# Inverse DFT of a long convolution, split into even and odd outputs

## What was changed

With w' = pi - w, cos(w't) is cos(wt) for even t and -cos(wt) for odd t, and the sines take the opposite signs. So the forward stage now adds and subtracts the two products of a chunk (Xe = Yr + Yr', Ze = Yi - Yi', Xo = Yr - Yr', Zo = Yi + Yi'), and the inverse sums run over 8 frequency chunks in place of 16, once for even and once for odd outputs. The four products themselves stay in f32 scratch tiles. A step of the inverse stage makes 512 outputs (256 even, 256 odd) in one bank with 32 matmuls; the projections and the tail still go by 256 outputs, and the tail's last product is written in two pieces with a stride of 2. The inverse constants are four matrices of half the size in total.

```diff
--- before.py
+++ after.py
@@ -175,14 +175,13 @@
     c["cof"] = fwd2_layout(np.cos(np.outer(2 * mm + 1, w_lo)))
     c["sef"] = fwd2_layout(np.sin(np.outer(2 * mm, w_lo)))
     c["sof"] = fwd2_layout(np.sin(np.outer(2 * mm + 1, w_lo)))
-    w_store = np.concatenate([w_lo, np.pi - w_lo])
-    tt = np.arange(L, dtype=np.float64)
-
-    def inv_layout(M):
-        return _bf(M.reshape(16, 128, 8, 256).transpose(2, 1, 0, 3).reshape(8, 128, 4096))
-
-    c["csi"] = inv_layout(np.cos(np.outer(w_store, tt)))
-    c["ssi"] = inv_layout(np.sin(np.outer(w_store, tt)))
+    def inv2_layout(M):
+        return _bf(M.reshape(8, 128, 4, 256).transpose(2, 1, 0, 3).reshape(4, 128, 2048))
+
+    c["cei"] = inv2_layout(np.cos(np.outer(w_lo, 2 * mm)))
+    c["sei"] = inv2_layout(np.sin(np.outer(w_lo, 2 * mm)))
+    c["coi"] = inv2_layout(np.cos(np.outer(w_lo, 2 * mm + 1)))
+    c["soi"] = inv2_layout(np.sin(np.outer(w_lo, 2 * mm + 1)))
     c["ident"] = _bf(np.eye(128))
     tl = np.linspace(0.0, 1.0, L, dtype=np.float32)[:, None]
     bands = 16
...
@@ -466,8 +467,10 @@
         kE = KA[:, 0:8192].rearrange("p (a c) -> p a c", a=16)
         kO = KA[:, 8192:16384].rearrange("p (a c) -> p a c", a=16)
         uT = UT[:, :].rearrange("p (a c) -> p a c", a=16)
-        Yr = YA[:, 0:8192].rearrange("p (a c) -> p a c", a=16)
-        Yi = YA[:, 8192:16384].rearrange("p (a c) -> p a c", a=16)
+        Xe = YA[:, 0:4096].rearrange("p (a c) -> p a c", a=8)
+        Ze = YA[:, 4096:8192].rearrange("p (a c) -> p a c", a=8)
+        Xo = YA[:, 8192:12288].rearrange("p (a c) -> p a c", a=8)
+        Zo = YA[:, 12288:16384].rearrange("p (a c) -> p a c", a=8)
 
         def tmf(i):
             return TM[:, i * 1024:(i + 1) * 1024].bitcast(F32)
@@ -784,17 +787,21 @@
                 tt("dve", T[5][0], T[5][1], ('T', 5), ('P', 6), ALU.subtract)
                 tt("dve", T[8][0], T[8][1], ('T', 6), ('T', 2), ALU.mult)
                 tt("dve", T[9][0], T[9][1], ('T', 7), ('T', 3), ALU.mult)
-                tt("dve", Yr[:, fc, :], ("YA", "Yr", fc), ('T', 8), ('T', 9), ALU.subtract)
+                tt("dve", T[8][0], T[8][1], ('T', 8), ('T', 9), ALU.subtract)
                 tt("dve", T[3][0], T[3][1], ('T', 6), ('T', 3), ALU.mult)
                 tt("dve", T[2][0], T[2][1], ('T', 7), ('T', 2), ALU.mult)
-                tt("dve", Yi[:, fc, :], ("YA", "Yi", fc), ('T', 3), ('T', 2), ALU.add)
+                tt("dve", T[3][0], T[3][1], ('T', 3), ('T', 2), ALU.add)
                 tt("pool", T[10][0], T[10][1], ('T', 4), ('T', 0), ALU.mult)
                 tt("pool", T[11][0], T[11][1], ('T', 5), ('T', 1), ALU.mult)
-                tt("pool", Yr[:, 8 + fc, :], ("YA", "Yr", 8 + fc), ('T', 10), ('T', 11), ALU.subtract)
+                tt("pool", T[10][0], T[10][1], ('T', 10), ('T', 11), ALU.subtract)
                 tt("pool", T[1][0], T[1][1], ('T', 4), ('T', 1), ALU.mult)
                 tt("pool", T[0][0], T[0][1], ('T', 5), ('T', 0), ALU.mult)
-                tt("pool", Yi[:, 8 + fc, :], ("YA", "Yi", 8 + fc), ('T', 1), ('T', 0), ALU.add)
-            YALL = [("YA", "Yr", fc) for fc in range(16)] + [("YA", "Yi", fc) for fc in range(16)]
+                tt("pool", T[1][0], T[1][1], ('T', 1), ('T', 0), ALU.add)
+                tt("dve", Xe[:, fc, :], ("YA", "Xe", fc), ('T', 8), ('T', 10), ALU.add)
+                tt("dve", Ze[:, fc, :], ("YA", "Ze", fc), ('T', 3), ('T', 1), ALU.subtract)
+                tt("pool", Xo[:, fc, :], ("YA", "Xo", fc), ('T', 8), ('T', 10), ALU.subtract)
+                tt("pool", Zo[:, fc, :], ("YA", "Zo", fc), ('T', 3), ('T', 1), ALU.add)
+            YALL = [("YA", n, fc) for n in ("Xe", "Ze", "Xo", "Zo") for fc in range(8)]
             if stage == 5 and h == 0:
                 dbg_dump(YA[:, :], 16384, YALL)
             S.recycle("TM")
@@ -813,46 +820,70 @@
             if h == 1 and stage >= 7:
                 slab_issue_upto(3)
             step = 0
-            for tb in range(8):
-                sl = tb % 2
-                csI = KA[:, sl * 8192: sl * 8192 + 4096]
-                ssI = KA[:, sl * 8192 + 4096: (sl + 1) * 8192]
-                S.dma("sp", [(csI, csi_d[tb]), (ssI, ssi_d[tb])], writes=[("KA", "inv", sl)])
-                csI3 = csI.rearrange("p (a t) -> p a t", a=16)
-                ssI3 = ssI.rearrange("p (a t) -> p a t", a=16)
-                t0 = tb * 256
+            sub = 0
+            for tb5 in range(4):
+                sl = tb5 % 2
+                base = sl * 8192
+                islabs = []
+                for mi, src in enumerate((cei_d, sei_d, coi_d, soi_d)):
+                    ap = KA[:, base + mi * 2048: base + (mi + 1) * 2048]
+                    islabs.append(ap.rearrange("p (a t) -> p a t", a=8))
+                S.dma("sp", [(KA[:, base + mi * 2048: base + (mi + 1) * 2048], src[tb5])
+                             for mi, src in enumerate((cei_d, sei_d, coi_d, soi_d))], writes=[("KA", "inv", sl)])
                 for cc in range(4):
                     gc = 4 * h + cc
                     p = step % 2
                     step += 1
-                    by, bx, bz = 3 * p, 3 * p + 1, 3 * p + 2
-
-                    def slot(i):
-                        return TM[:, i * 544:(i + 1) * 544].bitcast(F32)
-                    pb0, a0, sz, gg = slot(p), slot(2 + p)[:, 0:256], slot(4 + p)[:, 0:256], slot(6 + p)[:, 0:256]
-                    k0, ka0, ksz, kgg = (("TM", n, p) for n in ("pb0", "a0", "sz", "gg"))
-                    pairs = [(Yr[:, fc, cc * 128:(cc + 1) * 128], csI3[:, fc, :]) for fc in range(16)] + \
-                            [(Yi[:, fc, cc * 128:(cc + 1) * 128], ssI3[:, fc, :]) for fc in range(16)]
-                    S.op("pe", mm_group(bank(by)[:, 0:256], pairs), reads=YALL + [("KA", "inv", sl)],
-                         writes=[("PS", by)])
-                    proj_conv_in(bx, wx0, kwx0, cc, gc, tb, pb0, k0)
-                    S.op("pe", mm_group(bank(bz)[:, 0:256],
-                                        [(wz[:, j, cc * 128:(cc + 1) * 128], hT[:, j, t0:t0 + 256]) for j in range(8)]),
-                         reads=HTALL + [kwz], writes=[("PS", bz)])
-
-                    def f(e, sz=sz, bz=bz, gc=gc):
-                        return e.activation(out=sz, in_=bank(bz)[:, 0:256], func=AF.Silu,
-                                            bias=bin_sb[:, 24 + gc:25 + gc], scale=1.0)
-                    S.op("act", f, reads=[("PS", bz), ("SM", "params")], writes=[ksz])
-                    conv_steps(pb0, k0, a0, ka0, gc)
-
-                    def f(e, gg=gg, a0=a0, sz=sz):
-                        return e.tensor_tensor(out=gg, in0=a0, in1=sz, op=ALU.mult)
-                    S.op("pool", f, reads=[ka0, ksz], writes=[kgg])
-
-                    def f(e, by=by, gg=gg, gc=gc, t0=t0):
-                        return e.tensor_tensor(out=yh[:, gc, t0:t0 + 256], in0=bank(by)[:, 0:256], in1=gg, op=ALU.mult)
-                    S.op("dve", f, reads=[("PS", by), kgg], writes=[("YH", "c", gc)])
+                    by = p
+                    cs = slice(cc * 128, (cc + 1) * 128)
+
+                    def f(e, by=by, cs=cs, islabs=islabs):
+                        last = None
+                        for half_, (xa, za, ci, si) in enumerate(((Xe, Ze, 0, 1), (Xo, Zo, 2, 3))):
+                            o = bank(by)[:, half_ * 256:(half_ + 1) * 256]
+                            n_ = 16
+                            i_ = 0
+                            for fc in range(8):
+                                for src, mi in ((xa, ci), (za, si)):
+                                    last = e.matmul(o, lhsT=src[:, fc, cs], rhs=islabs[mi][:, fc, :],
+                                                    start=(i_ == 0), stop=(i_ == n_ - 1))
+                                    i_ += 1
+                        return last
+                    S.op("pe", f, reads=YALL + [("KA", "inv", sl)], writes=[("PS", by)])
+                    for sb_ in range(2):
+                        tb = 2 * tb5 + sb_
+                        t0 = tb * 256
+                        q = sub % 2
+                        sub += 1
+                        bx, bz = 2 + q, 4 + q
+
+                        def slot(i):
+                            return TM[:, i * 544:(i + 1) * 544].bitcast(F32)
+                        pb0, a0, sz, gg = slot(q), slot(2 + q)[:, 0:256], slot(4 + q)[:, 0:256], slot(6 + q)[:, 0:256]
+                        k0, ka0, ksz, kgg = (("TM", n, q) for n in ("pb0", "a0", "sz", "gg"))
+                        proj_conv_in(bx, wx0, kwx0, cc, gc, tb, pb0, k0)
+                        S.op("pe", mm_group(bank(bz)[:, 0:256],
+                                            [(wz[:, j, cs], hT[:, j, t0:t0 + 256]) for j in range(8)]),
+                             reads=HTALL + [kwz], writes=[("PS", bz)])
+
+                        def f(e, sz=sz, bz=bz, gc=gc):
+                            return e.activation(out=sz, in_=bank(bz)[:, 0:256], func=AF.Silu,
```

(24 more changed lines are left out.)

## The program it belongs to

```python
def bidir_long_conv(u, k_fwd, k_bwd, d_skip):      # u: (8, 2048, 1024)
    n = 2 * L
    k_two = jnp.concatenate([k_fwd.at[0].add(k_bwd[0]), zeros, k_bwd[1:][::-1]])
    y = jnp.fft.irfft(jnp.fft.rfft(u, n=n, axis=1) * jnp.fft.rfft(k_two, n=n, axis=0), n=n, axis=1)[:, :L]
    return y + u * d_skip

def reference(x, ...):
    h = rms_norm(x, g_norm)
    proj = h @ w_in + b_in                          # 1024 -> 8192 columns
    x0, x1, v = short_conv(proj[..., :3072])        # 3 taps
    v = bidir_long_conv(v * x1, k_fwd, k_bwd, hyena_d)
    out_h = (v * x0 * silu(hy_z)) @ w_hyena_out
    out_p = (pool_mixer(pl_in) * silu(pl_z)) @ w_pool_out
    merged = gates[0] * out_h + gates[1] * out_p
    return rms_norm(x + merged @ w_out, g_final)
```

## Baseline

| | |
|---|---|
| time, two runs | 1508.42 and 1666.31 us (median 1587.37) |
| profiled execution: time, span of its slowest core | 1505.11 us, 1503.1 us |
| spans of the 8 cores | 1487.7 to 1503.1 us |
| busy: TensorE, its weight loads, VectorE | 1302.6, 733.3, 632.2 us |
| busy: ScalarE, GpSimd | 404.7, 329.9 us |
| chain that ended last | PE 73%, DVE 9%, POOL 5%, issue 4%, ACT 4%, DMA 3% |
| inverse matmuls (all steps, both halves) | 2048 of 128x256, busy 243.1 us |

### One profiled run, no edit

One profiled execution on the slowest core, in us unless ns is written; L12 is line 12 of the kernel. 1 busy time (PEld: TensorE's weight loads), 2 busy tenths in 40 slices (PEclk: granted clock), 3 DMA queues, 4 the chain that ended last, 5 costly groups with the idle time before them and its releaser, 6 DMA issues.

```text
span 1503.1 us, 20223 instructions; the slowest of 8 cores (1487.7 to 1503.1 us)
## 1 busy us (share of the span) xinstructions
PE 1302.6 (87%) x7168; PEld 733.3 (49%) x7240; DVE 632.2 (42%) x793; ACT 404.7 (27%) x684; POOL 329.9 (22%) x262
## 2 busy tenths in 40 slices
PE   1359987987499998988999659999999999999997
PEld 0123443433288884343344348888444455444433
DVE  1574455999222223355799712222111002312246
ACT  4422352111022222144111012222121344321133
POOL 0000022655211111012454601111000103633300
PEclk9999999999599996599788669999999999999999
DMA  8112001223522325000212592220240700241257
GB/s 248 36 15 42 1 0 43 59 72 100 93 91 80 114 78 84 1 0 15 57 56 71 128 124 114 113 113 5 42 53 4 88 12 1 29 70 20 38 184 264
DMA packets 47322, 103.59 MB, mean 69 GB/s; under 512 B 4183, under 2 KB 27735, under 8 KB 43095
## 3 DMA queue, kind: packets, MB, share of 16 engines
q1 hardware_dynamic: 23256, 78.71, 16.1%
q0 software_dynamic: 23968, 23.59, 12.3%
HBM read 117.50 MB, written 8.39 MB: 84 GB/s over the span
## 4 chain that ended last, share of the span: by engine, by line
PE 73%; DVE 9%; POOL 5%; issue 4%; ACT 4%; DMA 3%; SPq 0%; DVEq 0%; POOLq 0%; ACTq 0%
PE ps L318 72%; DVE s_TM L648 4%; DMA s_UT<-w_in 3%; POOL s_YA L663 2%; PE ps L942 1%; POOL s_YH L992 1%; ACT s_TM L643 1%; DVE s_TM L638 1%; POOL s_TM L762 1%; ACT s_TM L982 1%; ACT s_TM L341 1%; DVE s_TM L762 1%; DVE s_TM L767 1%; DVE s_DF L424 1%; ACT s_DF L409 1%
## 5 line engine op out<-in xcount | busy, mean ns | idle before, releaser
L318 PE MATMUL ps<-s_KA,s_YA 128*128 128x256 bf16 x2048 | 243.1, 279 | 25.7 <-DVE s_YA L762 25.7
L318 PEld LDWEIGHTS ps<-s_KA,s_YA 128*128 128x128 bf16 x2048 | 204.9, 100 | 54.6 <-issue 26.7
L488 DVE SCALAR_TENSOR_TENSOR s_TM<-s_TM,s_cw 128x256 f32<-128x256 f32 x128 | 62.0, 484 | 229.2 <-ACT s_TM L483 222.5
L318 PE MATMUL ps<-s_HT,s_UT 128*128 128x256 bf16 (+2 forms) x1024 | 127.2, 277 | 30.8 <-DMA s_UT<-w_in 30.8
L318 PE MATMUL ps<-s_YH,s_DF 128*128 128x512 bf16 x500 | 121.2, 383 | 7.7 <-DVE s_YH L854 4.4
L318 PE MATMUL ps<-s_HT,s_YA 128*128 128x512 bf16 x500 | 117.2, 393 | 11.8 <-ACT s_DF L630 10.7
L318 PEld LDWEIGHTS ps<-s_HT,s_UT 128*128 128x128 bf16 x1024 | 100.9, 99 | 46.6 <-issue 32.2
L318 PE MATMUL ps<-s_KA,s_DF 128*128 128x512 bf16 x438 | 111.7, 416 | 12.0 <-DVE s_TM L767 10.3
L850 POOL TENSOR_TENSOR s_TM<-s_TM 128x256 f32<-128x256 f32 x64 | 46.5, 726 | 336.7 <-DVE s_TM L488 336.7
L318 PE MATMUL ps<-s_w4h,s_h3T 64*128 64x512 f32 x128 | 109.9, 1059 | 9.5 <-DVE s_w4h L568 9.5
L318 PE MATMUL ps<-s_UT,s_DF 128*128 128x512 bf16 x440 | 109.0, 408 | 0.6
(11 more groups left out here) (107 smaller groups left out, 1541.2 us busy)
## 6 DMA issues: line engine op xcount, KB each, us to landing
s_KA<-csi SPq DMA_DIRECT2D x16, 1024.0 KB, 6.5
s_KA<-ssi SPq DMA_DIRECT2D x16, 1024.0 KB, 9.6
s_KA<-x SPq DMA_DIRECT2D x24, 512.0 KB, 6.2
out<-s_YH SPq DMA_DIRECT2D x16, 512.0 KB, 5.4
s_DF<-w_in POOLq DMA_DIRECT2D x5, 1024.0 KB, 13.2
s_YA<-x SPq DMA_DIRECT2D x8, 512.0 KB, 17.3
s_YA<-w_in POOLq DMA_DIRECT2D x4, 1024.0 KB, 18.5
s_UT<-w_in POOLq DMA_DIRECT2D x4, 1024.0 KB, 19.5
```

The lines of the kernel that those rows point to most:

```text
L318: last = e.matmul(out_ap, lhsT=l, rhs=r, start=(i == 0), stop=(i == n - 1))
L488: return e.scalar_tensor_tensor(out=acc, in0=pb[:, k:k + 256], scalar=cw_sb[:, 24 * k + chunk:24 * k + chunk + 1], in1=acc, op0=ALU.mult, ...
```

## Expected

The prediction took TensorE to bound the inverse stage and the VectorE and GpSimd chain the forward stage's first half, TensorE with VectorE close behind its second. 1508 - 112 + 50 gave about 1446 us, range 1418 to 1490.

## Timing with the edit

New time over old: 0.9586, so faster.

The changed kernel takes 1440.9 us (median of 9 runs) against 1503.9 us (median of 8): a ratio of 0.9586, 95% interval 0.957 to 0.9602, so 63 us less. In some runs of either kernel the cores of one die have a lower granted clock and take longer; the ratios, and the times given for the experiments, leave such runs out. The profiled execution's slowest core has a span of 1444.3 us, 58.8 us under the one of before.

What follows compares the result with a forecast made beforehand.

Steps and rivals of the forecast that it cites:

- The inverse stage loses 1024 matmuls at 0.109 us, 112 us: Inverse stage, paced by TensorE: halving the matmuls from 2048 to 1024, same 256 columns each, removes 112 us.
- The other engines stay under the new step: Inverse stage: VectorE, ScalarE and GpSimd stay under a 3.5 us step of 32 matmuls, so nearly all 112 us is won.
- Each forward chunk pays two operations on both engines: Forward stage: two more operations each on VectorE and GpSimd cost some 3.1 us per chunk, 46 us over 16 chunks.
- 4 for f32 results and the longer tail: Forward stage: f32 results in place of bf16 and the longer tail before the inverse stage cost 4 us.
- Side by side: Forward stage: VectorE and GpSimd do their two added operations at the same time, some 3.1 us per chunk.
- The way to the slower side: Forward stage: longer waits halve TensorE's clock, a chunk's 64 matmuls take 28.3 us, 187 us more, 1583 us; chance 0.06 slower.

## Afterwards

### Why the prediction was right, and where its reasons were thin

The kernel went from 1503.9 to 1440.9 us for one reason on each side. Half of the inverse matmuls are gone, worth 110 to 112 us. Two more operations on VectorE and two on GpSimd per chunk of the forward stage cost 45 us by the run without them (1392.7 us), or 48 by 16 chunks that grew by 3.0 us each.

- *The inverse stage loses 1024 matmuls at 0.109 us, 112 us.* Right: from the arrival of their weights on, the two inverse stages became 112.4 us shorter on the slowest core (110.1 by the medians over the cores), and TensorE stayed busy without a gap at 0.109 us a matmul.
- *The other engines stay under the new step, by an estimate from their shares of busy time.* The conclusion held, but the argument does not carry it. With half of the inverse matmuls left out of the kernel before, still at 256 outputs a step and with two PSUM banks, the time was 1416.9 us, a gain of only 85. TensorE waited some 0.5 us in every second step for the chain ScalarE, VectorE, GpSimd, VectorE that ends by freeing the bank, though none of these engines was busy for 38% of the stage: from the start of a sum to the release of its bank passed 7.5 us, and two steps of matmuls need only 7.0. With four banks by turns the time was 1395.7 us, a gain of 107. The change also widened the step to 512 outputs, so that a bank is refilled only after 7.0 us of other matmuls, and its trace has no such wait. The wider step was not run by itself. The term was right by the change's shape, not by the shares.
- *Each forward chunk pays two operations on both engines, side by side, 3.1 us; 46 us in all, and 4 for f32 results and the longer tail.* Right in mechanism and nearly in size. A chunk went from 16.3 to 19.3 us in half 0. In half 1 the slowest core of before had been held by TensorE at 16.8 us (granted clock 0.81), so its forward stage lost 20.5 us there and not 24; the median core lost 47.5 us in both. With the four operations left out the kernel took 1392.7 us, with a chunk of 16.3 us again: 45 us. The 4 us put down for the f32 results and the longer tail cannot be seen as a term of their own: 8 chunks at 3.0 us make the whole 24 us of half 0. The sum 1508 - 112 + 50 came to 1446, and 4.5 of the 5 us of error are the start from a single run of 1508.42 us where the median was 1503.9.
- *"Side by side"* was a lucky phrase. On these operations the two engines do not each keep their own pace: their starts alternate, and a pair costs 1.67 us, where VectorE alone does one in 0.60 to 0.68 and GpSimd took 1.26 for one while VectorE read from PSUM. The pair thus costs nearly the sum of the two. That one engine waits for the other is read from this and was not shown separately. With GpSimd's two moved to VectorE the chunk fell to 18.3 us and the kernel to 1422.0 us. The prediction's sum came right because its price was read from rows in which both engines were at work. The Trainium skill (SBUF — State Buffer, "Who interferes with whom") says that a VectorE instruction with two SBUF inputs contends with a GpSimd instruction that reads SBUF; the trace agrees, with 1.7 us beside GpSimd and 0.68 alone for the same shape.
- *The way to the slower side: TensorE's clock at half in the forward stage, 1583 us.* Its mechanism shows, its size does not. The prediction held it unlikely because the clock was 1.00 from 290 to 320 us before the change; just behind that window, after a wait of 2.4 us, it was 0.53 from 322.7 to 326 us. In the kernel after, following a wait of 3.7 us for VectorE, it was 0.50 from 295.1 to 300.8 us and 1.00 behind that, so that 32 matmuls took 9.88 us where they take 7.07 at the full clock. The slower way priced all 64 matmuls of a chunk at half. As it is, TensorE needs 9.9 + 7.1 = 17 us of a chunk of 19.3 us in half 0, and 9.9 + 8.6 = 18.5 in half 1, where the rest of its matmuls ran at a granted 0.81 on the slowest core (742.5 to 750 us). VectorE's chain still ends last and the loss is hidden, in half 1 by less than 1 us.

### What to carry to other kernels

Price work that is moved to another stage by the engine chain which sets that stage's pace, from rows in which the same neighbours are busy: here that gave 46 us, measured as 45 to 48, against 112, and the sign was never in doubt. When a step of the bound engine is shortened, compare it with the latency of the chain that frees its buffer, not with the busy share of that chain's engines; here two more banks brought back 22 of the 27 us that were missing. And before splitting elementwise work over VectorE and GpSimd, look whether the operation of each becomes longer while the other runs.

### What the runs showed of the hardware

- VectorE and GpSimd, both with two f32 SBUF operands over 128x512, alternate: starts 1.67 us apart, 0.5 us offset, 1.7 us each. VectorE alone did such operations every 0.60 us, so two of them (1.20 us) were quicker than one on each engine (1.67 us).
- With one operand of VectorE's operation in PSUM, VectorE was not slowed by GpSimd: 0.69 us on VectorE, within 1.26 us of GpSimd, for the same shape.
- In the second forward stage of before, two cores of one die (4 and 5) ran at a granted clock of 0.81 with 8.58 us per 32 matmuls of 512 columns, where the six others took 7.07 us at the full clock for most such groups. On those six a chunk was paced by VectorE there as well.
